# Two-block float32 layer on one core: mixer tiles in another order, triangle products in two rounded passes, another first stage

## What was changed

The mixer's tiles come in another order (`gv` after the second pair of `q` and `k`), and the attention's steps stand at other quarters, four or five apart. `sp` now also rounds its result into a `hi` (ScalarE), a new event `lo` one quarter later makes the rest (VectorE), and the triangle's and later-block products run on `hi` and `lo` as two products of rounded float32 with rounded constants, in place of one float32 product. Buffers move to make room: the gates go to `gates`, and several tensors get rounded views of the same memory. In the first stage the first weights come in two halves with a semaphore each, ScalarE evicts three of the eight turned feature tiles that VectorE evicted, the first two output tiles start one after the other, the norm is spread half a tile earlier, and VectorE splits two weight tiles ahead of the copies of the spatial weights.

```diff
-TILE_KINDS = [("v", 4), ("q", 2), ("k", 2), ("gk", 2), ("gv", 4), ("q", 2), ("k", 2), ("gq", 2), ("gg", 4)]
+TILE_KINDS = [("v", 4), ("q", 2), ("k", 2), ("gk", 2), ("q", 2), ("k", 2), ("gv", 4), ("gq", 2), ("gg", 4)]
...
-    attend = {(8, 0): 0, (9, 0): 1, (10, 1): 2, (11, 2): 3, (13, 0): 4, (14, 2): 5, (17, 0): 6, (17, 3): 7, (18, 3): 8,
-              (19, 3): 9, (20, 3): 10, (21, 3): 11, (22, 3): 12, (23, 3): 13}
+    attend = {(8, 0): 0, (9, 1): 1, (10, 2): 2, (11, 3): 3, (13, 0): 4, (14, 1): 5, (15, 2): 6, (16, 2): 7, (17, 3): 8,
+              (19, 0): 9, (20, 1): 10, (21, 1): 11, (22, 2): 12, (23, 3): 13}
...
-              (11, 1): [("turn_gv", 0)], (12, 1): [("turn_gv", 1)], (13, 1): [("turn_gv", 2)], (14, 1): [("turn_gv", 3)],
-              (15, 0): [("kv", 0)], (15, 2): [("kv", 1)], (16, 0): [("kv", 2)], (16, 2): [("kv", 3)],
-              (22, 1): [("silu", 0)], (23, 1): [("gated", 0), ("gated", 1)]}
-    for n in range(4):
-        for part, kind in enumerate(("o", "ms", "unit", "turn_o")):
-            at = (23, 3) if (kind, n) == ("turn_o", 3) else (19 + n, part)
-            others[at] = [(kind, n)] + others.get(at, [])
+              (15, 1): [("turn_gv", 0)], (16, 1): [("turn_gv", 1)], (16, 3): [("kv", 0)], (17, 0): [("kv", 1)],
+              (17, 1): [("turn_gv", 2)], (18, 1): [("turn_gv", 3)], (18, 2): [("kv", 2)], (18, 3): [("kv", 3)],
+              (19, 1): [("o", 0), ("ms", 0)], (19, 2): [("unit", 0)], (19, 3): [("turn_o", 0)],
+              (20, 0): [("o", 1), ("ms", 1)], (20, 2): [("unit", 1)], (20, 3): [("turn_o", 1)],
+              (21, 0): [("o", 2), ("ms", 2)], (21, 2): [("unit", 2)], (21, 3): [("turn_o", 2)],
+              (22, 0): [("o", 3), ("ms", 3)], (22, 1): [("unit", 3), ("silu", 0)],
+              (23, 0): [("turn_o", 3)], (23, 1): [("gated", 0), ("gated", 1)]}
...
+            if split:
+                order.append(("lo", split.pop()))
             if shaped:
-                order.append(("sp", shaped.pop()))
+                split.append(shaped.pop())
+                order.append(("sp", split[0]))
...
-        neg_one = sb("minus_ones", P)
-        neg_tri = sb("minus_lower_triangle", P)
+        neg_one = sb("minus_ones", P, F32R)
+        neg_tri = sb("minus_lower_triangle", P, F32R)
...
-            unit(0, 0, w_in, 0, D)
+            for half, landed in enumerate((first_landed, raw_landed[0])):
+                cs = slice(half * P, (half + 1) * P)
+                sp.dma_start(raw[0][:, :].rearrange("p (k n) -> p k n", n=UNIT)[:, :, cs],
+                             rows(w_in)[:, :, D + half * P:D + (half + 1) * P]).then_inc(landed, 16)
...
-            for kt in range(2):
-                stream(0, (0, 1), 1, made(MADE["x0"]), first=kt, last=kt + 1)
-                turn_x(2 + kt)
+            for k in range(2):
+                stream(0, (k,), 1, made(MADE["x0"]), first=0, last=2)
+                turn_x(2 + k)
...
             for n in range(2, 8):
-                stream(n // 4, (n % 4,), 1)
                 if n == 2:
+                    stream(0, (n,), 1, first=0, last=4)
                     spread_rms("n1")
+                    stream(0, (n,), 1, first=4)
                     pe.wait_ge(table_kept, 2)
                 else:
-                    v_turn(n - 3)
-            v_turn(5)
+                    stream(n // 4, (n % 4,), 1)
+                v_turn(n - 2)
...
                 elif kind == "tri":
                     pair, which, blocks, width = item(n)
-                    sp, zb = E[n % 3], Z[n % 2]
-                    pe.wait_ge(sp_done, n + 1)
+                    halves, zb = (E_hi, E_lo[n % 3]), Z[n % 2]
+                    pe.wait_ge(sp_lo, n + 1)
                     for e in range(HEADS_AT_ONCE):
-                        pe.matmul(zb[:, e * S:e * S + width], neg_tri[:, :], sp[:, e * S:e * S + width],
-                                  start=False, stop=True, skip_group_check=True)
+                        for sp in halves:
+                            pe.matmul(zb[:, e * S:e * S + width], neg_tri[:, :], sp[:, e * S:e * S + width],
+                                      start=False, stop=True, skip_group_check=True)
                     if which > 0:
-                        pe.wait_ge(later_done, 4 * pair + 2 * which)
+                        pe.wait_ge(later_split, 2 * pair + which)
...
-                            old = later[which][:, e * cols:(e + 1) * cols]
-                        mm = pe.matmul(zb[:, e * S + P:e * S + P + cols], neg_one[:, :], old,
-                                       start=False, stop=True, skip_group_check=True)
+                            old = [sp[:, e * cols:(e + 1) * cols] for sp in (later_hi[which], later_lo[which])]
+                        for sp in old:
+                            mm = pe.matmul(zb[:, e * S + P:e * S + P + cols], neg_one[:, :], sp,
+                                           start=False, stop=True, skip_group_check=True)
...
             for d in range(2, KT):
+                if d % 2 == 0:
+                    act.wait_ge(x_turned, d + 1)
+                    act.activation(tile(x, d), X_BANKS[d % 4][:, :], ACT.Copy).then_inc(act_kept, 1)
                 scale_x(d)
...
+                elif kind == "sp":
+                    width = item(n)[3]
+                    act.wait_ge(sp_done, n + 1)
+                    if n >= 1:
+                        act.wait_ge(tri_done, n)
+                    act.activation(heads(E_hi, 0, width), heads(E[n % 3], 0, width), ACT.Copy).then_inc(sp_hi, 1)
+                elif kind == "lo":
+                    pair, which, blocks, width = item(n)
+                    if which < 2:
+                        act.wait_ge(later_done, 4 * pair + 2 * which + 2)
+                        if pair > 0:
+                            act.wait_ge(tri_done, n - 1)
+                        act.activation(later_hi[which + 1], later[which + 1], ACT.Copy).then_inc(later_rounded, 1)
...
-            for d in range(2):
-                split_scaled_x(d)
-            for k in range(2):
-                weights(0, k)
+            split_scaled_x(0)
+            weights(0, 0)
+            split_scaled_x(1)
+            weights(0, 1)
...
             for n in range(2):
                 scale_v(n)
+            for n in range(2):
+                weights(1, n)
...
-            for n in range(8):
-                rest(0, n, normed[n % 2], MADE["n1"] + n)
-                if n < KT - 1:
-                    make_n1(n + 1)
-                if n >= 2:
-                    scale_v(n)
+            for n in range(2, 8):
+                for m in ((1,), (2, 3), (4,), (5,), (6,), (7,))[n - 2]:
+                    rest_n1(m - 1)
+                    make_n1(m)
+                scale_v(n)
                 weights(n // 4 + 1, n % 4)
...
+                elif kind == "lo":
+                    pair, which, blocks, width = item(n)
+                    dve.wait_ge(sp_hi, n + 1)
+                    if which < 2:
+                        dve.wait_ge(later_done, 4 * pair + 2 * which + 2)
+                    dve.tensor_tensor(heads(E_lo[n % 3], 0, width), heads(E[n % 3], 0, width),
+                                      heads(E_hi.bitcast(F32), 0, width), ALU.subtract).then_inc(sp_lo, 1)
+                    if which > 0:
+                        dve.wait_ge(later_rounded, 2 * pair + which)
+                        dve.tensor_tensor(later_lo[which], later[which], later_hi[which].bitcast(F32),
+                                          ALU.subtract).then_inc(later_split, 1)
```

More of the change, by code:

```diff
@@ L104, in mixer_schedule @@
               ("tile", 7)]
-    shaped = []
+    shaped, split = [], []
     for t in range(8, 24):
@@ L179, in build @@
         under_lo0 = scratch.enter_context(nc.sbuf_tensor("under_lo0", [P, KT * S], F32))
+        scores_r = scratch.enter_context(nc.sbuf_tensor("scores_low", [P, 6 * S], F32R))
+        yb_r = scratch.enter_context(nc.sbuf_tensor("scores_high", [P, 4 * S], F32R))
+        ssum_r = scratch.enter_context(nc.sbuf_tensor("later_low", [P, S], F32R))
+        spread_r = scratch.enter_context(nc.sbuf_tensor("later_high", [P, S], F32R))
         scratch.close()
@@ L182, in build @@
         lo0 = sb("operand_lo0", KT * S, F32R)
+        shared = sb("ada_or_attention", 6 * S)
+        yb = sb("conv_or_gate", 4 * S)
+        ssum = sb("square_sums", S)
+        spread = sb("inverse_rms_diagonals", S)
         hi1 = sb("operand_hi1", KT * S, F32R)
@@ L197, in build @@
         cvec = sb("c_silu", KT)
-        ssum = sb("square_sums", S)
-        spread = sb("inverse_rms_diagonals", S)
         rms = sb("rms_by_token", 2 * NBLK)
@@ L226, in build, with tile @@
         Z = [two_aux, two_banks]
+        def tile(buf, n):
+            return buf[:, bass.ds(n * S, S)]
         gq = [mixw[:, p * S:(p + 1) * S] for p in range(2)]
@@ L240, in build @@
         later = [None, ssum[:, :], under_lo0[:, 6 * S:6 * S + 6 * P]]
+        E_lo = [scores_r[:, 2 * j * S:2 * (j + 1) * S] for j in range(3)]
```

(106 more changed lines are left out.)

2 lines of the change are left out of this document (removed).

## The program it belongs to

```python
# first block
h = rmsnorm(x, norm_mix_g)
u, v, bg, cg, xs, ga, gb = split(h @ w_in)
u = gelu(u); v = rmsnorm(gelu(v), norm_v_g)
a = spatial_gating(u, v, w_s, b_s)
...
# second block
h = modulate(rms_norm(x, g_norm1), shift1, scale1)
sb_q, sb_k, sb_v, gq, gk, gv, gg, gf = split(h @ w_in_2)
# stick-breaking attention, 8 heads of 64, query blocks of 128
z = q @ k.T * d ** -0.5
log_one_minus = where(mask, log_sigmoid(-z), 0)
between = reverse cumulative sum over later keys of log_one_minus
weights = where(mask, exp(log_sigmoid(z) + between), 0)
o_sb = weights @ v
# gated linear attention: state_c = decay_c * state_{c-1} + k_dec_c.T @ v_c; o = q @ state_c
o_gla = unit_rms(o) * g_gla_out * silu(gg)
x = x + (1 + gate1) * (concat([o_sb, o_gla]) @ w_out_2)
...
```

## Baseline

| What | Value |
| --- | --- |
| Median of three runs | 1482.09 us (1481.13 to 1482.18) |
| The profiled execution, its span | 1483.25 us, 1481.4 us |
| Mean granted TensorE clock | 0.991 |
| TensorE busy | 1451.7 us (98% of the span) |
| TensorE weight loads busy | 1178.9 us (80%) |
| VectorE busy | 792.3 us (53%) |
| ScalarE busy | 553.2 us (37%) |
| GpSimd busy | 25.8 us (2%) |
| Share of TensorE in the chain that ended last | 95% |

### Its profile

One profiled execution on the slowest core, in us unless ns is written; L12 is line 12 of the kernel. 1 busy time (PEld: TensorE's weight loads), 2 busy tenths in 40 slices (PEclk: granted clock), 3 DMA queues, 4 the chain that ended last, 5 costly groups with the idle time before them and its releaser, 6 DMA issues.

```text
span 1481.4 us, 18214 instructions
## 1 busy us (share of the span) xinstructions
PE 1451.7 (98%) x6623; PEld 1178.9 (80%) x6623; DVE 792.3 (53%) x1032; ACT 553.2 (37%) x709; POOL 25.8 (2%) x48
## 2 busy tenths in 40 slices
PE   7999999999999999999999899999989999999997
PEld 6788888888888888888888777666778888888886
DVE  5756445566355445445545646455555554564564
ACT  4453213223224423314124434434535433552343
POOL 1000000000000000000000000000000000000000
PEclk9999999999999999999999899999999999999999
DMA  6242554334432243352422212111131332332221
GB/s 202 89 143 82 187 171 131 124 132 155 167 113 86 89 152 128 105 179 85 149 91 86 86 58 85 57 57 35 64 102 57 113 108 78 99 110 88 85 85 57
DMA packets 135341, 158.20 MB, mean 107 GB/s; under 512 B 2561, under 2 KB 129135, under 8 KB 135295
## 3 DMA queue, kind: packets, MB, share of 16 engines
q1 hardware_dynamic: 128544, 131.08, 27.2%
q0 software_dynamic: 6272, 26.31, 5.3%
q10 hardware_dynamic: 479, 0.17, 0.0%
HBM read 155.46 MB, written 2.10 MB: 106 GB/s over the span
## 4 chain that ended last, share of the span: by engine, by line
PE 95%; DVE 2%; ACT 1%; issue 1%; DMA 0%; ACTq 0%; DVEq 0%
PE bank L482 30%; PE bank L484 29%; PE bank L483 29%; PE aux L807 1%; PE aux L783 1%; PE aux L505 1%; PE bank L783 1%; ACT weights_hi L860 1%; DVE weights_lo L1233 0%; PE aux L597 0%; PE aux L686 0%; PE aux L775 0%; PE bank L775 0%; PE aux L518 0%; PE aux L793 0%
## 5 line engine op out<-in xcount | busy, mean ns | idle before, releaser
L482 PE MATMUL bank<-operand_hi,weights_hi 128*128 128x512 f32 x1936 | 764.5, 395 | 9.0 <-DVE operand_lo L1245 5.6
L483 PE MATMUL bank<-operand_lo,weights_hi 128*128 128x512 f32 x1936 | 756.6, 391 | 0.0
L484 PE MATMUL bank<-operand_hi,weights_lo 128*128 128x512 f32 x1936 | 756.3, 391 | 0.0
L482 PEld LDWEIGHTS bank<-operand_hi,weights_hi 128*128 128x128 f32 x1936 | 365.4, 189 | 93.6 <-issue 13.7
L484 PEld LDWEIGHTS bank<-operand_hi,weights_lo 128*128 128x128 f32 x1936 | 365.3, 189 | 76.9
L483 PEld LDWEIGHTS bank<-operand_lo,weights_hi 128*128 128x128 f32 x1936 | 365.7, 189 | 73.8
L1233 DVE TENSOR_TENSOR weights_lo<-raw,weights_hi 128x1024 fp32r<-128x1024 f32 (+1 forms) x244 | 296.1, 1214 | 147.5 <-ACT weights_hi L860 141.9
L860 ACT ACTIVATE weights_hi<-raw 128x1024 fp32r<-128x1024 f32 (+1 forms) x244 | 253.5, 1044 | 300.1 <-PE bank L484 300.1
L865 ACT ACTIVATE operand_hi<-value 128x512 f32 (+1 forms) x80 | 50.6, 633 | 116.4 <-DVE value L1457 34.0
L1718 DVE SCALAR_TENSOR_TENSOR conv_or_gate<-bank,vector_table,conv_or_gate 128x511 f32<-128x511 f32 x44 | 32.9, 747 | 80.6 <-ACT conv_or_gate L1176 78.7
L1243 DVE TENSOR_TENSOR operand_lo<-value,operand_hi 128x512 fp32r<-128x512 f32 (+1 forms) x80 | 55.0, 688 | 35.5 <-ACT operand_hi L865 35.5
(11 more groups left out here) (221 smaller groups left out, 696.7 us busy)
## 6 DMA issues: line engine op xcount, KB each, us to landing
raw<-in_w_in SPq DMA_DIRECT2D x40, 1024.0 KB, 5.4
raw<-in_w_ff SPq DMA_DIRECT2D x32, 1024.0 KB, 5.4
ada_or_attention<-in_w_ada POOLq DMA_DIRECT2D x16, 1536.0 KB, 7.5
raw<-in_w_up SPq DMA_DIRECT2D x22, 1024.0 KB, 5.1
raw<-in_w_out SPq DMA_DIRECT2D x8, 1024.0 KB, 4.9
raw<-in_w_down SPq DMA_DIRECT2D x8, 1024.0 KB, 5.0
raw<-in_w_proj_a SPq DMA_DIRECT2D x4, 1024.0 KB, 6.3
raw<-in_w_proj_b SPq DMA_DIRECT2D x4, 1024.0 KB, 6.3
```

Source lines behind the costliest of these rows:

```text
L482: pe.matmul(dst[:, :], wh, ah, start=(kt == 0), stop=False)
L483: pe.matmul(dst[:, :], wh, al, start=False, stop=False)
L484: mm = pe.matmul(dst[:, :], wl, ah, start=False, stop=(kt == k_tiles - 1))
```

## Expected

TensorE was taken to bound the kernel in the mixer, with VectorE and ScalarE about half free. The terms 12 - 2 + 4 + 1 = 15 us off 1482.1 gave 1467 us, with 1461 to 1475 holding it 8 times in 10.

## On the chip

The edit hardly moved the run time (+0.42%).

The changed kernel takes 1488.07 us (median of six runs, 1487.16 to 1492.26) beside 1481.97 us for the kernel before: a ratio of 1.0042, with a 95% interval of 1.0032 to 1.0052. The profiled execution spans 1485.9 us, 4.5 us more than the 1481.4 us of before.

The account below looks back on a forecast made before the run.

Parts of the forecast that it names:

- the price of the products: Mixer, triangle and later-block products: 29.1 us at the float32 rate, 14.7 in two rounded passes; gain put at 12 us.
- should hide this: Mixer: steps four or five parts apart instead of three should cover a rounding and a subtraction, a microsecond each, per step.
- 2 us of waits: Mixer: TensorE waits expected because the first state read has two parts until its turn instead of three; 2 us lost.
- about half free: Mixer: VectorE and ScalarE said to be about half free while TensorE is busy all of a 20 us stretch.
- the first state read of the linear attention: Mixer: only two parts until its turn instead of three, expected to bring 2 us of waits.
- 4 us off the first stage: First stage: most of 3.6 us TensorE idle and about 1.8 us lower-clock loss should go, a 4 us gain.
- 1 us off its first matmul: First stage: the first matmul needs one split weight tile instead of two, a gain of 1 us.
- The gap at 40 us: First stage: part of TensorE's 3.6 us idle between 30 and 80 us, most of which should go.
- The way to the other side: Mixer: 1.5 us wait at twelve steps, 18 us, clock falling, first-stage gain lost: near 1488 us; slower by over 0.2%: 0.07.

## Afterwards

### Why the prediction was wrong

The main cause: TensorE had no idle time in the mixer, and with the change it has 11.8 us of it between 900 and 1064 us, as much as the rounded products save (11.3 us). About 3.6 us at the lower clock, behind two of these waits, come on top. Of the two parts of the mixer's change, the rounded products alone come out even (1483.15 us beside 1482.21, ratio 1.0007, interval 0.9997 to 1.0017), because their savings turn into 9.6 us of waits and some lower clock; the new order of tiles and steps, alone and with float32 products, costs 5 us (1487.23 us, ratio 1.0034, interval 1.0024 to 1.0044). Both together, with the first stage of before, take 1487.9 us (1.0041). The ratios add up within their intervals: the slowdown is that of the order, and the missing gain is that of the waits that the rounding brings.

- Right: the price of the products. The prediction put the gain of two rounded passes at 12 us; the distances between starts give 11.3 us (4.50 us for a pair of heads instead of 7.32).
- Wrong, and decisive: that the wider spacing of the attention's steps, four or five quarters of a tile apart, "should hide this" (the rounding and the subtraction ahead of each triangle), leaving 2 us of waits. The premise was misread from the diff: the old steps were not three quarters apart but 4, 5, 5, 6, 6, 10, 3 and then six times 4, and old and new steps fill the same 63 quarters, so the shortest distance grew and the room did not. Nor did it hide more: with rounded products and the first stage of before, triangles waited 2.8 us in the old order and 5.2 us in the new one. And the prediction looked at one chain, from the scores to the triangle, and at the engines' mean load, "about half free". Only 3.8 of the 11.8 us of waits stand before triangles. The other 8.0 us stand before products of the linear attention and before the output product. ScalarE and VectorE work in the order in which their instructions stand: from 900 to 1054 us the rounding raised VectorE's busy time from 83.55 to 99.54 us of 154 and ScalarE's from 69.21 to 81.89 us, and whatever stood behind it came later. With one and the same placement of all events (the linear attention's moved apart), the state reads waited 2.3 us with float32 products and 9.5 us with rounded ones, which shows it. The times, 1485.26 and 1495.46 us, hold another loss as well: behind its longer waits the rounded kernel's clock was 0.93 over 154 us, up to 10.8 us.
- Wrong: that the new order was free. It was taken as the cover for the longer chain and given no price, but for the first state read of the linear attention, which has two quarters instead of three until its turn. That turn did wait 2.2 us, as foreseen. But the order by itself, with float32 products, brings 4.5 us of waits, all before the linear attention's products and the output product, and none before a triangle: some of the linear attention's steps got less room (its state products stand in pairs one quarter apart, where each had stood two quarters from the next). Moving the linear attention's events apart gave about 2 us of this back (1485.26 us).
- Wrong: 4 us off the first stage, and 1 us off its first matmul. The first large product starts at 12.01 us instead of 11.77, behind turns of the input that had waited 3.75 us for its transfer; in other traces it starts at about 11.5 us with either first stage. The gap at 40 us went as forecast, but the next product, which needs the normed operands, was bound by a chain of VectorE and ScalarE. VectorE's two weight splits ahead of it delayed the first normed operand from 36.79 to 38.09 us, and the next large product from 73.34 to 74.65 us. TensorE arrived earlier and waited 3.9 us there instead of 1.6, and ran behind it at the lower clock (0.91 from 60 to 80 us; before, it was 0.91 from 40 to 60 us). The medians with the old and the new first stage, 1487.9 and 1488.07 us, cannot be told apart.
- The way to the other side that the prediction named (1.5 us of wait at each of twelve triangles, 18 us, a falling clock, the first stage's gain lost) had the time almost to the microsecond, 1488 us for 1488.07, and part of its mechanism: the clock did fall behind two of the waits, and the first stage gained nothing. But three of the twelve triangles waited, 3.8 us in all, and the rest of the loss lay elsewhere, so the match of the number is luck.

What stays open: which part of the order's 5 us belongs to the tile order itself. Moving events brought about 2 us back, and 1.2 us of wait before the output product stayed in both float32 runs; the tile order with the old spacing of the attention was not tried.

### What to carry to other kernels

Where one engine is busy without a gap, work put on the engines that feed it has to be judged by what stands behind it in their queues at each of its waits, not by their mean load: a cheaper product that needs about 30 us more rounding and subtracting on two half-free engines came out even. A wait removed there can come back one step on: with two gatings moved behind the last eviction of the mixer, 3.0 us of wait ahead of the output product became 2.3 us inside it, and the time stayed at 1488.1 us; so measure the order and the arithmetic of such a change apart before shipping them together. Removing a gap early in a chain gained nothing here, as a later step was bound by the serial work of two other engines.

### What the runs showed of the hardware that was not expected

A short wait of TensorE can cost more than itself. In the changed kernel 3.04 us of idle before the output product, at 1057 us, were followed by a lower clock:

```profile
1058.00:1060.00 2.00, 2.00 (x8) 1.53 (x7) 1.27 (x2) 1.99 (x2) 0.00 (x0) 0.59 0.06 18
1060.00:1062.00 2.00, 2.00 (x7) 1.57 (x6) 0.90 (x2) 0.83 (x2) 0.00 (x0) 0.56 0.98 326
```

From 1058 to 1062 us TensorE is busy throughout and was granted 0.59 and 0.56 of the full clock, a mixture of its two levels of 1.2 and 2.4 GHz; 0.41 x 2 + 0.44 x 2 = 1.7 us are lost on top of the wait. The wait of 1.85 us at 920 us was followed by 0.50 from 922 to 924 us, while that of 2.2 us at 1014 us was not: the granted clock stayed at 1.00 from 1010 to 1030 us. The same mixer with the first stage of before had the same three waits (1.84, 2.22 and 3.00 us), and there it was the other way round: only the middle one was followed by a lower clock.

```profile
1010.00:1030.00 20.00, 16.53 (x91) 11.27 (x91) 12.54 (x21) 10.69 (x18) 0.64 (x1) 0.91 0.16 54
...
1058.00:1060.00 2.00, 2.00 (x11) 1.65 (x10) 1.11 (x2) 1.99 (x2) 0.00 (x0) 1.00 0.09 15
```

So equal waits do not cost the same, and a single trace says little about which wait will cost clock. Where several waits of about 3 us followed each other (the linear attention's events moved apart, rounded products), the loss by the clock was up to 10.8 us beside 14.4 us of waits.
